# Fourth tile of a decoder block's first norm: turned by two DMA transposes instead of TensorE, with three smaller edits at the start, the out projection and the end

**Profiler page.** One profiled execution on the slowest core, in us unless ns is written; L12 is line 12 of the kernel. 1 busy time (PEld: TensorE's weight loads), 2 busy tenths in 40 slices (PEclk: granted clock), 3 DMA queues, 4 the chain that ended last, 5 costly groups with the idle time before them and its releaser, 6 DMA issues.

```text
span 1028.1 us, 15592 instructions; the slowest of 8 cores (1024.6 to 1028.1 us)
## 1 busy us (share of the span) xinstructions
PE 966.2 (94%) x5598; PEld 454.7 (44%) x5598; DVE 574.9 (56%) x844; ACT 387.8 (38%) x599; POOL 214.7 (21%) x282
## 2 busy tenths in 40 slices
PE   0499999999999999999999999999999999999995
PEld 0444444444444444444444444444444444444444
DVE  0347859596968786878978621244121243353654
ACT  3366545554545454545367611100111100233233
POOL 3000323232221212122665210000100001123214
PEclk9999999999999999999999999999999999999997
DMA  9980473755462634032902252200522202110222
GB/s 202 189 217 1 65 120 40 108 83 72 75 109 93 138 108 69 5 58 32 144 12 41 42 82 41 41 1 1 93 42 41 41 1 43 29 54 30 83 82 83
DMA packets 44651, 72.26 MB, mean 70 GB/s; under 512 B 19600, under 2 KB 21904, under 8 KB 42528
## 3 DMA queue, kind: packets, MB, share of 16 engines
q0 software_dynamic: 21600, 45.36, 28.5%
q1 hardware_dynamic: 22976, 25.91, 8.2%
HBM read 108.15 MB, written 8.45 MB: 113 GB/s over the span
## 4 chain that ended last, share of the span: by engine, by line
PE 74%; DVE 13%; DMA 4%; issue 4%; ACT 3%; POOL 1%; DVEq 0%; ACTq 0%; POOLq 0%
PE psum L1001 29%; PE psum L613 21%; PE psum L1017 14%; DVE rden L790 5%; PE psum L943 4%; DMA wadaB<-w_ada_l 4%; PE psum L765 2%; DVE cv L688 2%; DVE pT L753 2%; PE psum L741 1%; DVE nrm L791 1%; ACT cv L685 1%; DVE u L676 1%; DVE xres L1049 1%; PE psum L472 1%
## 5 line engine op out<-in xcount | busy, mean ns | idle before, releaser
L613 PE MATMUL psum<-h,ws 128*128 128x512 bf16 (+1 forms) x1744 | 365.8, 363 | 4.2 <-DVE cv L696 2.0
L1001 PE MATMUL psum<-h,fws 128*128 128x512 bf16 x1408 | 305.9, 379 | 0.0
L613 PEld LDWEIGHTS psum<-h,ws 128*128 128x128 bf16 x1744 | 162.0, 98 | 181.2 <-issue 24.6
L1001 PEld LDWEIGHTS psum<-h,fws 128*128 128x128 bf16 x1408 | 137.8, 98 | 167.8 <-issue 2.9
L1009 ACT ACTIVATE sg<-psum 128x512 bf16<-128x512 f32 (+1 forms) x89 | 52.4, 591 | 308.8 <-PE psum L1001 308.7
L1011 DVE TENSOR_TENSOR mg<-psum,sg 128x512 bf16<-128x512 f32 (+1 forms) x89 | 60.8, 684 | 192.3 <-PE psum L1001 187.9
L1017 PE MATMUL psum<-mg,fwo 128*128 128x512 bf16 (+1 forms) x760 | 153.2, 363 | 0.7 <-DVE mg L1011 0.7
L804 POOL TENSOR_TENSOR mg<-nrm,cv 128x256 bf16<-128x256 f32 x64 | 61.0, 952 | 290.9 <-DVE nrm L793 175.0
L790 DVE RECIPROCAL rden<-rden 128x256 f32<-128x256 f32 x64 | 111.7, 1746 | 12.8 <-ACT rden L788 12.4
L1024 DVE SCALAR_TENSOR_TENSOR xres<-psum,modc,xres 128x512 f32<-128x512 f32 (+1 forms) x104 | 73.5, 709 | 76.8 <-PE psum L1017 76.8
L1017 PEld LDWEIGHTS psum<-mg,fwo 128*128 128x128 bf16 x760 | 74.3, 98 | 78.9 <-issue 1.2
(11 more groups left out here) (102 smaller groups left out, 700.2 us busy)
## 6 DMA issues: line engine op xcount, KB each, us to landing
ws<-w_in_l POOLq DMA_DIRECT2D x50, 256.0 KB, 6.1
fws<-w_fi_l POOLq DMA_DIRECT2D x44, 256.0 KB, 4.7
wadaB<-w_ada_l POOLq DMA_DIRECT2D x20, 512.0 KB, 7.2
xres<-xtok SPq DMA_DIRECT2D x8, 1024.0 KB, 10.8
xres<-xt SPq DMA_DIRECT2D x8, 1024.0 KB, 6.3
out<-xres SPq DMA_DIRECT2D x12, 512.0 KB, 3.4
fwo<-w_fo_l POOLq DMA_DIRECT2D x22, 256.0 KB, 7.0
wadaA<-w_ada_l POOLq DMA_DIRECT2D x4, 512.0 KB, 22.5
```

Of the source, the lines that this page charges most:

```text
L613: P.op("pe", [lambda e, k=k: e.matmul(bank(b)[:, 0:n], lhsT=WS[s * 1024 + k * 128, s * 1024 + (k + 1) * 128], rhs=hk(k, col, n), start=(k ...
L1001: P.op("pe", [lambda e, k=k, w=w, wo=wo, b=b: e.matmul(bank(b), lhsT=w[wo + k * 128, wo + (k + 1) * 128], rhs=hk(k, 128 + tt * 512, 512), ...
```

**Old kernel.**

| | us |
|---|---|
| time, median of 3 (1028.56 to 1029.44) | 1028.96 |
| the profiled execution's own time | 1029.82 |
| its span | 1028.1 |
| TensorE matmul busy | 966.2 (94%) |
| VectorE busy | 574.9 (56%) |
| ScalarE busy | 387.8 (38%) |
| stretch 0 to 48: TensorE busy | 9.54 |
| stretch 62 to 97: TensorE busy | 32.53 of 35 |
| stretch 97 to 135: TensorE busy | 37.18 of 38 |
| stretch 1005 to 1028.1: TensorE busy | 10.98, granted clock 0.77 |

**Task.**

```python
h = rms_norm(x, g_mix) * (1 + sc1) + sh1          # sh.., sc.., ga.. = split(silu(c) @ w_ada + b_ada)
z = h @ w_in + b_in
q, k, v, conv_b, conv_c, conv_x, gate_a, gate_c = split(z)
attn = sliding_window_sink_attention(q, k, v, sinks)           # window 128, 16 heads of 64, 2 kv heads
conv = conv_b * causal_depthwise_conv(conv_c * conv_x, conv_w) # 3 taps
x = x + ga1 * ((sigmoid(gate_a) * attn + sigmoid(gate_c) * conv) @ w_out)
h = rms_norm(x, g_ffn) * (1 + sc2) + sh2
g, u = split(h @ w_ffn_in)                                     # 2 x 2816
x = x + ga2 * ((silu(g) * u) @ w_ffn_out)
return rms_norm(x, g_final)
```

**Patch.** Four edits. (1) Tile 3 of the first norm: its squares, roots and scalings get a `prio` lower by 8, and the 32 blocks are turned by two DMA transposes on the SP queue from `xn3` into a new SBUF buffer `xt3`; VectorE (5 of 8) and ScalarE (3 of 8) apply scale and shift from there. (2) After tile 1's scalings ScalarE runs one tiny Tanh. (3) `rstd_short`, used for the two halves of the last tile, makes its diagonal matrix in pieces of 128 columns (ScalarE alone for the first half; VectorE and ScalarE for the second), without the scheduler's extra 1.5 us before the spreading matmul; for the second half five matmuls that feed nothing are put on TensorE in between. (4) The out projection and what follows take PSUM banks 4, 5, 0, 1, 2, 3 in place of 0 to 5.

```diff
+    XT3 = buf("xt3", A_X + 4096, 4096, BF16)
...
-        def rstd_short(srcs, n, sd, b, late):
+        def rstd_short(srcs, n, sd, b, early):
...
-            P.op("dve", lambda e: e.tensor_tensor(out=d[o + 512, o + 512 + n].rearrange("p (i t) -> p i t", i=nk),
-                                                  in0=IDENT.t[:].rearrange("p (o t) -> p o t", o=1).to_broadcast([128, nk, 128]),
-                                                  in1=d[o + 8, o + 8 + nk].rearrange("p (i o) -> p i o", o=1).to_broadcast([128, nk, 128]),
-                                                  op=ALU.mult),
...
+            for i in range(nk):
...
+                if early or i % 2:
+                    P.op("act", lambda e, i=i: e.activation(out=d[o + 512 + i * 128, o + 640 + i * 128], in_=IDENT.t[:], func=AF.Copy,
+                                                            scale=d[o + 8 + i, o + 9 + i]), **io)
+                else:
+                    P.op("dve", lambda e, i=i: e.tensor_scalar(out=d[o + 512 + i * 128, o + 640 + i * 128], in0=IDENT.t[:],
+                                                               scalar1=d[o + 8 + i, o + 9 + i], scalar2=None, op0=ALU.mult), **io)
+            if not early:
+                P.op("pe", [lambda e: e.matmul(bank(5), lhsT=FO[0, 128], rhs=FO[0, 512], start=True, stop=True) for _ in range(5)],
+                     reads=[FO.iv(0, 512)], writes=[pv_(5)], cost=1.1, after=(mark[-1],))
             P.op("pe", [lambda e: e.matmul(bank(b)[:, 0:n], lhsT=ONESF.t[:], rhs=d[o + 512, o + 512 + n], start=True, stop=True)],
-                 reads=[ONESF.iv(), d.iv(o + 512, o + 512 + n)], writes=[pv_(b)], cost=4 * n / 2400 + 0.1, lat=late)
+                 reads=[ONESF.iv(), d.iv(o + 512, o + 512 + n)], writes=[pv_(b)], cost=4 * n / 2400 + 0.1)
...
         def prep(tt):
+            if tt == 3:
+                P.prio -= 8
...
         def turned(tt):
+            if tt == 3:
+                x3 = XT3.t[:].rearrange("p (i k t) -> p k i t", k=8, i=4)
+                for i in range(2):
+                    P.op("sp", lambda e, i=i: e.dma_start_transpose(out=XT3[i * 2048, (i + 1) * 2048].rearrange("p (m t) -> p m t", m=16),
+                                                                    in_=XN3[i * 2048, (i + 1) * 2048]),
+                         ..., dma=f"d_xt{i}", cost=0.1, nbytes=700000, prio=0)
+                for k in range(8):
...
+                    if k % 3 == 2:
+                        P.op("act", lambda e, k=k, to=to: e.activation(out=to, in_=x3[:, k], func=AF.Identity,
+                                                                       bias=MODC[k, k + 1], scale=A1[k, k + 1]), cost=act_us(512), **io)
+                    else:
+                        P.op("dve", lambda e, k=k, to=to: e.tensor_scalar(out=to, in0=x3[:, k], scalar1=A1[k, k + 1],
+                                                                          scalar2=MODC[k, k + 1], op0=ALU.mult, op1=ALU.add), cost=0.4, **io)
+                return
             turn(XN if tt == 2 else XN3, 4, 128 + 512 * tt, None, ("dve", "act") if tt == 2 else ("dve",))
...
         scale(X, 4096, 4, 5, XN1, ("dve", "act", "dve", "act"))
+        P.op("act", lambda e: e.activation(out=RSTD[19, 20], in_=EPSC.t[:], func=AF.Tanh), reads=[EPSC.iv()], writes=[RSTD.iv(19, 20)], cost=1.5,
+             after=(P.last["act"],))
...
-                rstd_short([(ACC, (i % 2) * 512)] + list(more), n, (RS, ro), sb, 0.0 if len(on_dve) == 8 else 1.5)
+                rstd_short([(ACC, (i % 2) * 512)] + list(more), n, (RS, ro), sb, len(on_dve) < 8)
...
-        banks[:] = [0, 1, 2, 3, 4, 5]
+        banks[:] = [4, 5, 0, 1, 2, 3]
```

More of the change, by code:

```diff
@@ L479, in rstd_of @@
                      reads=[d.iv(o + i, o + i + 128)], writes=[pv_(b)], cost=0.9, prio=P.prio + 8)
-        def rstd_short(srcs, n, sd, b, late):
+        def rstd_short(srcs, n, sd, b, early):
             nk = n // 128
+            mark = []
             d, o = sd
@@ L487, in rstd_short @@
             for m, (t, a) in enumerate(srcs):
-                P.op("pe", [lambda e, m=m, t=t, a=a, i=i: e.matmul(bank(b)[:, i:i + 1], lhsT=t[a + i * 128, a + (i + 1) * 128],
+                mark.append(P.op("pe", [lambda e, m=m, t=t, a=a, i=i: e.matmul(bank(b)[:, i:i + 1], lhsT=t[a + i * 128, a + (i + 1) * 128],
                                                                    rhs=ONESF.t[:, 0:1], start=(m == 0 and i == 0),
                                                                    stop=(m == last and i == nk - 1), skip_group_check=True) for i in range(nk)],
-                     reads=[ONESF.iv(), t.iv(a, a + n)], writes=[pv_(b)], cost=0.25 * nk)
+                     reads=[ONESF.iv(), t.iv(a, a + n)], writes=[pv_(b)], cost=0.25 * nk))
             P.op("act", lambda e: e.activation(out=d[o, o + nk], in_=bank(b)[:, 0:nk], func=AF.Sqrt, bias=EPSC.t[:], scale=1.0 / D),
@@ L495, in rstd_short @@
                  reads=[d.iv(o, o + nk)], writes=[d.iv(o + 8, o + 8 + nk)], cost=0.16)
-            P.op("dve", lambda e: e.tensor_tensor(out=d[o + 512, o + 512 + n].rearrange("p (i t) -> p i t", i=nk),
-                                                  in0=IDENT.t[:].rearrange("p (o t) -> p o t", o=1).to_broadcast([128, nk, 128]),
-                                                  in1=d[o + 8, o + 8 + nk].rearrange("p (i o) -> p i o", o=1).to_broadcast([128, nk, 128]),
-                                                  op=ALU.mult),
-                 reads=[IDENT.iv(), d.iv(o + 8, o + 8 + nk)], writes=[d.iv(o + 512, o + 512 + n)], cost=0.1 + n / 900)
+            for i in range(nk):
+                io = dict(reads=[IDENT.iv(), d.iv(o + 8, o + 8 + nk)], writes=[d.iv(o + 512 + i * 128, o + 640 + i * 128)], cost=0.25)
+                if early or i % 2:
[7 more added lines that the diff above has]
+                     reads=[FO.iv(0, 512)], writes=[pv_(5)], cost=1.1, after=(mark[-1],))
             P.op("pe", [lambda e: e.matmul(bank(b)[:, 0:n], lhsT=ONESF.t[:], rhs=d[o + 512, o + 512 + n], start=True, stop=True)],
-                 reads=[ONESF.iv(), d.iv(o + 512, o + 512 + n)], writes=[pv_(b)], cost=4 * n / 2400 + 0.1, lat=late)
+                 reads=[ONESF.iv(), d.iv(o + 512, o + 512 + n)], writes=[pv_(b)], cost=4 * n / 2400 + 0.1)
         def stats(src, a, nblk, s0, out, engs=("act",)):
@@ L565, in turned @@
         def turned(tt):
+            if tt == 3:
[3 more added lines that the diff above has]
+                                                                    in_=XN3[i * 2048, (i + 1) * 2048]),
+                         reads=[XN3.iv(i * 2048, (i + 1) * 2048)], writes=[XT3.iv(i * 2048, (i + 1) * 2048)], dma=f"d_xt{i}", cost=0.1,
+                         nbytes=700000, prio=0)
+                for k in range(8):
+                    io = dict(reads=[XT3.iv(), A1.iv(), MODC.iv(0, 8)], writes=[H.iv(k * NTH + 128 + 512 * tt, k * NTH + 640 + 512 * tt)])
+                    to = hk(k, 128 + 512 * tt, 512).rearrange("p (i t) -> p i t", i=4)
+                    if k % 3 == 2:
[5 more added lines that the diff above has]
+                return
             turn(XN if tt == 2 else XN3, 4, 128 + 512 * tt, None, ("dve", "act") if tt == 2 else ("dve",))
```

**Outcome.** Change in run time: -0.45%.

The changed kernel takes 1024.64 us (median; 1024.49 to 1024.85), beside it the kernel before 1029.17 us: a ratio of 0.9955, 95% interval 0.9944 to 0.9966. The profiled execution took 1024.64 us, its slowest core 1022.9 us. The 4.5 us come off at both ends of the kernel; the 521.4 us from the first out projection to the last out matmul are the same on nearly every core.

What follows compares the result with a forecast made beforehand. TensorE was taken to set the pace from 48 us except at the very end; gains of 1.3 (Tanh), 1.5 (transposes), 0.4 (banks) and 0.5 (end) summed to 3.7 us, giving 1025.2 us, range 1022.8 to 1028.6.

Steps and rivals of the forecast that it cites:

- The premise that TensorE sets the pace from 48 us on: From 48 us, except the very end: shortening TensorE's work or few waits shortens the kernel nearly one for one.
- The Tanh, counted at 1.3 us: At the start: ScalarE's 1.28 us table load moves into the wait for first weights, removing TensorE's 1.4 us `kT` wait.
- The transposes, counted at 1.9 us less 0.4: Tile 3, at 92 us: 32 transposes (1.96 us) leave TensorE, 1.9 us gained, less 0.4 for evictions the raised rank delays.
- The strongest way to the other side: Tile 3: transfers need twice the load's time, TensorE idles some 6 us, about 1031.5 us; slower overall given 0.10.
- The slack: Tile 3: 12.6 us from scaled tile (89.0) to first projection (101.6); transfer plus some 3 us scaling just fits.
- the row of 10.8 us: Profile row taken as nearest to a transpose transfer: load of a whole tile, 10.8 us to land among busy queues.
- The out projection's new order of PSUM banks, counted at 0.4 us: Out projection: its first banks remove at most the 0.6 us wait; 0.4 us counted.
- The end, counted at 0.5 us: Kernel end: diagonal (0.67 us) and spreading matmul (0.98) save about 0.3 each, less delay by five extra matmuls: 0.5 us.

**Why the prediction was right.**

The forecast was 1025.2 us, faster, from four terms that summed to 3.7 us; 4.5 us were measured (1029.17 to 1024.64). The direction and the size held, the second partly by luck. Two things carry the gain. Tile 3's 32 transposes left TensorE: with the DMA transposes and the raised rank of tile 3 alone the kernel took 2.7 us less (0.9975 of the kernel before). And GpSimd finished sooner at the end, since the scale of the last tile's first half was spread sooner: with that half's edit alone the kernel took 1.7 us less (0.9984). The second half's edit alone took 0.4 us off (0.9997, not told apart from none by the time, 0.18 us by the stretch), the Tanh alone nothing that the time can show (0.9999).

In the changed kernel the parts don't simply add up. On the median core of the traces the stretches from tile 1's last transposes to the second channel group's first merge, where Tanh and transposes act, took 1.75 us less together, where the transposes alone took 2.28 off; the stretch behind it to the first out projection 0.3 less, which is not explained; the end 1.82 less. The remaining 0.6 us lie ahead of tile 1's last transposes, where the medians of the eight traces run from 53.7 to 55.6 us without order by edit.

**The premise that TensorE sets the pace from 48 us on** was the step that failed. In the first channel group the loads of the tokens of tiles 2 and 3 are a second limit right behind it. In the traces ScalarE and VectorE run their operations in the scheduler's order whatever is late (605 and 841 in the same order in the changed kernel and in the one without this wait): a square that waits for its tokens holds up the evictions behind it, and TensorE then waits for a bank. With the order of all engines kept and only the wait for these tokens taken away, the stretch from the lone transpose of the halo's `v` to the second group's first merge took 89.67 us on every core, where the changed kernel takes 89.95 to 91.96, with the two least values on the two cores that come to it last. What is won ahead of this stretch is so partly waited away in it.

**The Tanh, counted at 1.3 us**: exact in its own place, where 8.63 us became 7.35 on every core, and worth little by itself. With the Tanh alone the stretch after it grew from 91.95 us to a median of 92.80 and as much as 93.40, and the time stayed (0.9999, 0.9988 to 1.0009). The Trainium skill, "ScalarE: Activation LUTs", section "What ACT_TABLE_LOAD costs", gives about 1283 ns for the load, with a drain about 2.66 us in all; the trace agrees on the load (1.28 us), and the 1.28 us won back show nothing of the rest.

**The transposes, counted at 1.9 us less 0.4**: too little by themselves. Alone, with the rank, they shortened the stretch by 2.28 us, from 91.95 to 89.67, and the whole kernel by 2.7. The strongest way to the other side, transfers too slow for the tile to be there in time, did not come about: from the first issue at 83.30 us to the first scaling at 90.66 it took 7.4 us, and the tile, scaled by 92.7, was needed near 100. The slack was not reckoned soundly: the row of 10.8 us is of 1 MB, half a tile's tokens and not a whole one's; 10.8 and 3 us are more than the 12.6 that were left; and twice 10.8 with 3 behind would have meant 12 us of idling, not 6. The Trainium skill, "DMA: Bandwidth & Descriptors", section "Latency and other measured facts", has 261 GB/s for a DMA transpose in one kernel; the trace here shows 202 to 225 GB/s in most quarters of a microsecond while they ran, somewhat less. The cost that was foreseen, evictions delayed by the raised rank, is there as a 1.2 us wait for `cx`, and was put too low at 0.4: with the rank taken back this wait went, another of 1.5 us came on the slowest core, and the stretch was 1.0 us shorter on the median core, of which the time shows nothing (0.9955 either way).

**The out projection's new order of PSUM banks, counted at 0.4 us**: nothing that can be seen. The wait of 0.6 us that they were to remove is in both traces, and from the first out projection to the last out matmul it is 521.4 us in both. They were not tried alone.

**The end, counted at 0.5 us**: the term most undersized, with 1.82 us measured (15.70 to 13.88 from the last out matmul to the end of the span). The prediction looked at the chain of the last tile's second half, where the diagonal went from 0.67 to 0.47 us and the spreading matmul from 0.98 to 0.67. That chain doesn't set the end: in the changed kernel it is 0.9 us later on one core than on another (its first scaling 6.13 and 5.22 us after the last out matmul) and the end is the same to 0.02 us. Nor do the stores: their last landing varies by 1.2 us among these cores, and is 1.5 us or more before the end. GpSimd sets it. It does six of the first half's eight scalings, its closing DRAIN ends 8.09 us after the last of them, and the span ends 0.23 us after that, on every core of every kernel here. Its scalings start when the first half's scale is spread, 3.06 us after the last out matmul before and 1.42 after the change; that is 1.64 us, and the edit of the first half alone gave 1.64 (15.70 to 14.06). The other 0.18 us are the scalings themselves, 4.32 us before and 4.14 without VectorE's long diagonal beside them; the edit of the second half alone gave 0.18 (15.70 to 15.52). That the scheduler's extra 1.5 us went was in the diff, and the sum had no term for it. Its price could have been read from the trace of the kernel before: the first half's diagonal was ready as the last out matmul ran, and the spreading matmul started 1.75 us after that matmul. All this of GpSimd is read from the traces; no run moved its work alone.

That the sum came out near the measured time is thus in part luck: 2.8 us were counted for Tanh and transposes and 1.75 came, 0.5 for the end and 1.82 came, and some 0.6 us of the difference lie where no edit is known to act.

**What to carry to other kernels.**

A wait that is taken out of the busiest engine is worth its length only if nothing else arrives just behind; read the waits of the neighbouring engines for a load that an earlier start would run into, best on the core that is earliest already. At the end of a kernel, look at the very last records, each engine's closing DRAIN among them, and at what stays the same to a few hundredths of a microsecond on all cores, before naming what sets the end: here neither the last arithmetic nor the last store did, though an account by the stores would have fitted the same numbers. Where cores differ by a few microseconds from the start, compare stretches between two instructions of the same core: here many of them repeat within 0.1 us and show parts that the whole time can't.

**What the runs showed of the hardware that was not expected.**

- GpSimd's closing DRAIN ended 8.09 us after its last instruction on all 64 cores traced, and the span 0.23 us after it. Work for GpSimd near the end of the kernel had to be done 8.3 us before the end; VectorE's last scaling ended 4.5 to 6.8 us before it.

- On the 32 cores of the four kernels where VectorE makes the second half's 128x256 diagonal in one piece, beside GpSimd's scalings, it took 0.53 to 0.96 us, and one of these scalings 0.90 or 0.91 instead of 0.73. On the 32 cores of the other four no scaling took more than 0.74. For the first half, ahead of these scalings, the same diagonal took 0.42 to 0.45 us in the kernel before.

- A DMA transpose of 512 KB from SBUF to SBUF held the issuing queue for 2.15 to 2.28 us, an ordinary store 0.33 to 0.45 us; each landed 4.6 to 4.7 us after its issue, the second queued behind the first.

```profile
L581 SPq DMA_TRANSPOSE xt<-xn x2: 2154/2215/2276, 83.3 to 85.6; - x2
...
DMA to landing us min/median/max: 4.6/4.7/4.7
```

- The scaling of a turned block of 512 tokens takes VectorE 0.41 us from SBUF in bf16 and took 0.53 to 0.55 us from PSUM.
